# A 31-tap depthwise convolution on TensorE: channels on the partitions, or eight token phases by 16 channels

### What is the reference?

```python
h = rms_norm(x, mix_norm_g)
z = h @ w_in                                   # 1024 -> 2048
lru_x, lru_gate, conf_a, conf_b = split(z)     # 512 channels each
y_lru = rg_lru(causal_dwconv(lru_x, 4 taps)) * gelu(lru_gate)
c = conf_a * sigmoid(conf_b)
c = causal_dwconv(c, conf_conv_w, conf_conv_b) # 31 taps, 512 channels
c = silu(layer_norm(c, conf_ln_g, conf_ln_b))  # over the 512 channels
x = x + concatenate([y_lru, c]) @ w_out
# then x += attention(rms_norm(x), mem); x += gated conv-FFN; final rms_norm
```

### What was edited?

The input of the convolution is stored by token phase, 8 phases of 260 columns. A first change of layout, 64 DMAs within SBUF (32 issued by SP, 32 by ScalarE), makes 32 tiles whose partition is (phase, channel of 16). There a tap is a step between phases and at most some columns, so 5 matmuls with 128x128 matrices do all 31 taps for a tile: 32 tiles in two halves of 130 and 127 columns, 320 matmuls in all instead of 620 of 410 columns. The 32 x 5 matrices are spread from a loaded table by GpSimd (19) and VectorE (13) during the last tiles of the first stage, whose work buffers there rotate over 2 instead of 3 sets. VectorE evicts, ScalarE makes the bfloat16 copy and the squares, and the sums, normalization and SiLU go over half of all tokens at a time. A second change of layout, 128 DMAs issued by SP, 64 for each half, brings the result back to channels on the partitions for the output projection. That works in chunks of 416 or 408 tokens, in the order of the phases; the residual is read and added with a stride.

```diff
+        cinS = WS2[:, 0:4 * 8 * 260].rearrange("p (j q n) -> p j q n", j=4, q=8)
+        cinP = WS0[:, 0:32 * 262].rearrange("p (i n) -> p i n", i=32)
+        mixC = WS0[:, 0:4 * 8 * 258].rearrange("p (j q n) -> p j q n", j=4, q=8)
+        HS = [(0, 130), (130, 257)]
+        WS_ = [0, 52, 104, 155, 206, 257]
...
+        st_of = lambda t: t % 3 if t < 12 else t % 2
+        before = lambda t: t - 3 if t < 14 else t - 2
...
+        TP = list(range(19))
+        TD = {62 + i: [19 + i] for i in range(5)}
+        TD.update({67 + i: [24 + i] for i in range(6)})
+        TD[73] = [30, 31]
+        def spread(h, i, done):
+            v = VW[i // 16][:, 40 * (i % 16):40 * (i % 16 + 1)].rearrange("p (m q o) -> p (m q) o", m=5, o=1)
+            h.tensor_tensor(out=TW[i].rearrange("p (m c) -> p m c", c=16), in0=v.broadcast_to([128, 40, 16]),
+                            in1=m16.rearrange("p (o c) -> p o c", o=1).broadcast_to([128, 40, 16]),
+                            op=ALU.mult).then_inc(done, 1)
...
         def sp_mix(h):
             h.wait_ge(cin_done, 20)
-            h.wait_ge(mixl_done, 20)
-            for c in range(NC):
-                h.dma_start(out=xrb[c], in_=xor_[c]).then_inc(d_xr[c], 16)
+            h.wait_ge(z_mm, len(ZU))
+            for g in range(8):
+                for q in range(0, 8, 2):
+                    h.dma_start(out=cinP[16 * q:16 * q + 16, 4 * g:4 * g + 4, 2:262],
+                                in_=cinS[16 * g:16 * g + 16, :, q, :]).then_inc(d_ci[g // 2], 16)
+            h.wait_ge(cv_mm, 64)
+            for hf, (o, e) in enumerate(HS):
+                for g in range(8):
+                    h.wait_ge(mixc_done, 32 * hf + 4 * g + 4)
+                    for q in range(8):
+                        h.dma_start(out=mixC[16 * g:16 * g + 16, :, q, o:e],
+                                    in_=mx4(g, o, e - o)[16 * q:16 * q + 16, :, :]).then_inc(d_mc[hf], 16)
...
+        def pe_conv(h, B):
+            hf, b = B // 8, B % 8
+            o, e = HS[hf]
+            if hf == 0:
+                if b % 2 == 0:
+                    h.wait_ge(d_ci[b // 2], 256)
+                h.wait_ge(pool_tw, sum(1 for i in TP if i < 4 * b + 4))
+                h.wait_ge(dve_tw, sum(1 for i in range(4 * b + 4) if i not in TP))
             for j in range(4):
-                mm_group(h, PS[j][:, 0:WC], [(DIAG[:, k * 4 + j, :], cinb[:, j, oc(c) + k:oc(c) + k + WC])
-                                             for k in range(31)]).then_inc(cv_mm, 1)
+                i = 4 * b + j
+                if B > 0:
+                    h.wait_ge(ev_done, 4 * (B - 1) + j + 1)
+                mm_group(h, PS[j][:, 0:e - o], [(T5[i][:, m, :], cinP[:, i, o + m + 1:e + m + 1]) for m in range(5)]
+                         ).then_inc(cv_mm, 1)
...
+        def pe_wout(h, c):
+            if c == 0:
+                h.wait_ge(d_wout, 128)
+                h.wait_ge(mixl_done, 20)
+                h.wait_ge(d_mc[0], 1024)
+            if c == 2:
+                h.wait_ge(d_mc[1], 1024)
...
         def act_mix(h):
             h.wait_ge(cin_done, 20)
             h.wait_ge(z_mm, len(ZU))
+            for g in range(8):
+                for q in range(1, 8, 2):
+                    h.dma_start(out=cinP[16 * q:16 * q + 16, 4 * g:4 * g + 4, 2:262],
+                                in_=cinS[16 * g:16 * g + 16, :, q, :]).then_inc(d_ci[g // 2], 16)
+            h.wait_ge(mixl_done, 20)
+            h.wait_ge(g2_mm, N)
+            for B in range(10):
+                act_sums(h, B)
+            act_std(h, 0)
+            for B in range(10, 16):
+                act_sums(h, B)
+            act_silu(h, 0)
+            act_std(h, 1)
+            act_silu(h, 1)
+            cast(h, ("a", 0))
+            for d in (0, 2, 4, 6):
+                act_q(h, 0, d)
```

More of the change, by code:

```diff
@@ L21 @@
 _o = 0
-for _n, _w in (("g1", 8), ("lcw", 16), ("lcb", 4), ("ba", 4), ("bx", 4), ("lam", 4), ("ccw", 124),
-               ("ccb", 4), ("lng", 4), ("lnb", 4), ("g2", 8), ("gm", 8), ("g3", 8), ("fcw", 72),
+for _n, _w in (("g1", 8), ("lcw", 16), ("lcb", 4), ("ba", 4), ("bx", 4), ("lam", 4),
+               ("ccb", 32), ("lng", 32), ("lnb", 32), ("m16", 16), ("bo", 8), ("g2", 8), ("gm", 8), ("g3", 8), ("fcw", 72),
                ("fcb", 24), ("gf", 8), ("mask", 17)):
@@ new lines, in build_nc @@
+        cinP = WS0[:, 0:32 * 262].rearrange("p (i n) -> p i n", i=32)
+        mixC = WS0[:, 0:4 * 8 * 258].rearrange("p (j q n) -> p j q n", j=4, q=8)
+        VW = [rb(39680, 640), xsreg[:, 3328:3968]]
+        m16 = rb(61216, 16)
+        XB16 = X.bitcast(BF16).rearrange("p s n -> p (s n)")
+        TW = [WS1[:, 7488:8128]] + [XB16[:, 24672 + 640 * i:24672 + 640 * (i + 1)] for i in range(15)] \
+            + [rb(56608 + 1280 * i, 640) for i in range(3)] + [xsreg[:, 640 * i:640 * (i + 1)] for i in range(5)] \
+            + [rb(24832 + 1280 * i, 640) for i in range(6)] + [WS0[:, 8384 + 640 * i:8384 + 640 * (i + 1)] for i in range(2)]
@@ new lines, in build_nc @@
+        T5 = [t.rearrange("p (m n) -> p m n", m=5) for t in TW]
+        HS = [(0, 130), (130, 257)]
+        WS0F = WS0.bitcast(F32)
+        cvR, cvRb = rf(33024, 20 * 257).rearrange("p (i n) -> p i n", i=20), rb(33024, 20 * 514).rearrange("p (i n) -> p i n", i=20)
+        cvW = WS0F[:, 4832:4832 + 12 * 257].rearrange("p (i n) -> p i n", i=12)
+        cvWb = WS0[:, 9664:9664 + 12 * 514].rearrange("p (i n) -> p i n", i=12)
+        cv4 = lambda b, o, n: cvR[:, 4 * b:4 * b + 4, o:o + n] if b < 5 else cvW[:, 4 * b - 20:4 * b - 16, o:o + n]
@@ new lines, in build_nc @@
+        cv1 = lambda i, o, n: cvR[:, i, o:o + n] if i < 20 else cvW[:, i - 20, o:o + n]
+        mx4 = lambda b, o, n: cvRb[:, 4 * b:4 * b + 4, 2 * o:2 * o + n] if b < 5 else cvWb[:, 4 * b - 20:4 * b - 16, 2 * o:2 * o + n]
+        mx1 = lambda i, o, n: cvRb[:, i, 2 * o:2 * o + n] if i < 20 else cvWb[:, i - 20, 2 * o:2 * o + n]
+        cvb = [rb(53584 + 1040 * i, 520) for i in range(2)]
+        sqb = [BD[:, 0:520], junk[:, 0:520]]
+        sm3 = WS2.bitcast(F32)[:, 0:780]
+        mean_s, var_s, rstd_s = ([sm3[:, 130 * (2 * a + h):130 * (2 * a + h + 1)] for h in range(2)] for a in range(3))
@@ L127, in build_nc @@
         XF = X[:, :, :].rearrange("p s n -> p (s n)")
-        rsb3 = [XF[:, 16912:17322], WS2.bitcast(F32)[:, 3792:4202]]
-        xrb = [XF[:, 3280 * c:3280 * (c + 1)] for c in range(NC)]
-        XT = [x.rearrange("p (k n) -> p k n", k=8) for x in xrb]
+        rsb3 = [XF[:, 16960:17370], WS2.bitcast(F32)[:, 3792:4202]]
+        XR = XF[:, 0:8 * 2056].rearrange("p (k n) -> p k n", k=8)
+        XT = [XR[:, :, 6 + WC * c:6 + WC * (c + 1)] for c in range(NC)]
         WIN = WS0[:, :].rearrange("p (k n) -> p k n", k=8)
@@ L198, in build_nc @@
         cv_mm, st_mm = sem("cv_mm"), sem("st_mm")
-        cvs_done, sqb_done, cvb_done, std_done = sem("cvs_done"), sem("sqb_done"), sem("cvb_done"), sem("std_done")
+        ev_done, sqb_done, cvb_done, std_done = sem("ev_done"), sem("sqb_done"), sem("cvb_done"), sem("std_done")
+        d_v, d_ci, d_mc = sem("d_v"), [sem("d_ci%d" % i) for i in range(4)], [sem("d_mc%d" % i) for i in range(2)]
+        d_xr67, pad_done = sem("d_xr67"), sem("pad_done")
         mean_done, msq_done, var_done, rstd_done = (sem("mean_done"), sem("msq_done"), sem("var_done"),
@@ L638, in dve_lru @@
         def dve_lru(h):
-            h.wait_ge(pool_init, 6)
+            h.wait_ge(pool_init, 5)
             dve_sq(h, 0)
@@ L680, in dve_lru @@
                     if o == 0:
-                        h.wait_ge(pool_lrus, 2)
+                        h.wait_ge(kv_mm, 8)
                     h.wait_ge(tg_done, o + 1)
                     h.wait_ge(z_mm, u + 1)
-                    oc0 = 416 * (t - NPT)
-                    h.scalar_tensor_tensor(out=cinb[:, j, 30 + oc0:30 + oc0 + W], in0=tgb[:, 0:W], scalar=1.0,
-                                           in1=zbank(u)[:, 0:W], op0=ALU.add, op1=ALU.mult).then_inc(cin_done, 1)
+                    s0 = 52 * (t - NPT)
+                    h.scalar_tensor_tensor(out=cinS[:, j, :, s0:s0 + 52],
+                                           in0=tgb[:, 0:W].rearrange("p (a q) -> p q a", q=8), scalar=1.0,
+                                           in1=zbank(u)[:, 0:W].rearrange("p (a q) -> p q a", q=8),
+                                           op0=ALU.add, op1=ALU.mult).then_inc(cin_done, 1)
                 for s in SCN.get(n, []):
                     dve_scan(h, s)
+                for i in TD.get(n, []):
+                    if i == 19:
+                        h.wait_ge(z_mm, ZU_END[14])
+                        h.wait_ge(d_v, 32)
+                    if i == 24:
+                        h.wait_ge(z_mm, ZU_END[15])
+                    if i == 30:
+                        h.wait_ge(z_mm, len(ZU))
+                    spread(h, i, dve_tw)
                 if j == 2 and NPT <= t + 1 < NT and len(DVE_K(t + 1)) > 0:
@@ L747, in pool_weights @@
             if t == 11:
```

(182 more changed lines are left out.)

107 lines of the change are left out of this document (47 added, 60 removed).

### Where does the old version spend its time?

How to read it: one execution, slowest core, us unless ns; L and a number is a source line. 1 busy time by engine, 2 the same in 40 slices (tenths; PEclk the granted TensorE clock), 3 DMA queues, 4 the chain that set the end, 5 groups by cost and what they waited for, 6 DMA issues and landing times.

```text
span 1500.2 us, 24419 instructions; the slowest of 8 cores (1496.4 to 1500.2 us)
## 1 busy us (share of the span) xinstructions
PE 1294.4 (86%) x7756; PEld 718.0 (48%) x7756; DVE 912.5 (61%) x1635; ACT 656.6 (44%) x1073; POOL 259.6 (17%) x454
## 2 busy tenths in 40 slices
PE   2988889787887299998699968999999999999884
PEld 1544444344443155554456545545555555555452
DVE  2457678775555644454466665766666666666665
ACT  0577786654555232232445443333333333333432
POOL 4222246532220700000100002001010010100111
PEclk7989998999999599999899999999999999999997
DMA  7767731201100291005300005005023050500025
GB/s 111 108 88 113 112 59 24 39 8 24 24 1 1 61 249 29 1 5 81 57 2 1 1 1 78 7 1 85 1 34 51 1 85 1 85 1 1 34 57 135
DMA packets 36683, 69.70 MB, mean 46 GB/s; under 512 B 1616, under 2 KB 27344, under 8 KB 34384
## 3 DMA queue, kind: packets, MB, share of 16 engines
q0 software_dynamic: 30416, 51.19, 22.8%
q1 hardware_dynamic: 6144, 16.95, 4.0%
HBM read 110.93 MB, written 8.39 MB: 80 GB/s over the span
## 4 chain that ended last, share of the span: by engine, by line
PE 64%; DVE 14%; issue 9%; ACT 9%; POOL 2%; DMA 1%; DVEq 1%; ACTq 0%; POOLq 0%
PE ps L220 56%; PE ps L395 2%; DVE R L1493 2%; ACT R L1446 1%; DVE R L1496 1%; DVE WS L622 1%; DVE X L608 1%; PE ps L1009 1%; DMA WS<-w_in 1%; DVE R L1506 1%; ACT R L1452 1%; PE ps L457 1%; PE ps L406 1%; ACT WS L1175 1%; DVE X L1521 1%
## 5 line engine op out<-in xcount | busy, mean ns | idle before, releaser
L220 PE MATMUL ps<-R,WS 128*128 128x410 bf16 (+2 forms) x3584 | 684.2, 345 | 68.6 <-DVE X L1514 14.3
L220 PEld LDWEIGHTS ps<-R,WS 128*128 128x128 bf16 x3584 | 346.7, 99 | 373.5 <-issue 119.2
L220 PE MATMUL ps<-WS 128*128 128x410 bf16 x1388 | 254.2, 339 | 23.2 <-DVE WS L925 23.1
L220 PEld LDWEIGHTS ps<-WS 128*128 128x128 bf16 x1388 | 136.2, 98 | 132.4 <-issue 27.5
L1443 ACT ACTIVATE R<-ps 128x410 f32<-128x410 f32 x120 | 61.4, 512 | 297.6 <-PE ps L220 297.6
L1493 DVE SCALAR_TENSOR_TENSOR R<-R,pvs 128x410 f32<-128x410 f32 x120 | 77.4, 645 | 158.0 <-ACT R L1446 149.3
L1514 DVE TENSOR_TENSOR X<-ps,X 128x410 f32<-128x410 f32 x240 | 129.0, 576 | 2.6 <-PE ps L220 1.2
L220 PE MATMUL ps<-R 128*128 128x512 bf16 (+3 forms) x424 | 106.4, 368 | 8.6 <-DVE R L1283 4.5
L1323 POOL COPY R<-R 128x2 f32<-128x2 f32 x96 | 22.4, 233 | 395.5 <-ACT R L1443 395.5
L1496 DVE SCALAR_TENSOR_TENSOR R<-R,pvs 128x410 f32<-128x410 f32 x120 | 77.5, 646 | 13.2 <-DVE R L1493 0.9
L513 ACT ACTIVATE X<-ps,sm 128x512 f32<-128x512 f32 (+2 forms) x68 | 44.8, 659 | 91.1 <-PE ps L457 90.4
(11 more groups left out here) (185 smaller groups left out, 1561.4 us busy)
## 6 DMA issues: line engine op xcount, KB each, us to landing
WS<-w_up POOLq DMA_DIRECT2D x24, 512.0 KB, 11.9
X<-xor SPq DMA_DIRECT2D x5, 1640.0 KB, 23.4
R<-xpt POOLq DMA_DIRECT2D x8, 1024.0 KB, 10.6
y<-X SPq DMA_DIRECT2D x8, 820.0 KB, 6.2
WS<-w_down POOLq DMA_DIRECT2D x6, 1024.0 KB, 20.7
WS<-w_in POOLq DMA_DIRECT2D x8, 512.0 KB, 14.6
xsreg<-xpt POOLq DMA_DIRECT2D x4, 1024.0 KB, 10.6
WS<-w_kv POOLq DMA_DIRECT2D x8, 512.0 KB, 14.7
```

The costliest lines, as they stand in the source:

```text
L220: ins = h.matmul(out, l, r, start=(i == 0), stop=(i == len(pairs) - 1))
```

### How long did it take before?

| | before |
|---|---|
| time, median of 3 runs | 1504.56 us |
| profiled execution: its own time | 1501.77 us |
| its span, slowest core (all: 1496.4 to 1500.2) | 1500.2 us |
| TensorE (PE) busy | 1294.4 us, 86% |
| VectorE (DVE) busy | 912.5 us, 61% |
| ScalarE (ACT) busy | 656.6 us, 44% |
| GpSimd (POOL) busy | 259.6 us, 17% |
| mean granted TensorE clock, slowest core | 0.947 |

### What was expected?

TensorE bounds the stage between input projection and first attention chunk before the change; after it, two layout changes stand on the path. 1504.6 - 16 (rebuilt stage) + 4 (spreads) = 1492 us, range 1466 to 1528.

### Faster or slower?

New time over old: 1.0144, so slower.

The changed kernel takes 1526.37 us (median of 4 runs) against 1504.55 us: the ratio is 1.0144, 95% interval 1.0109 to 1.018. It is 1.4%, some 22 us, slower; the forecast was 12 us faster, with 1528 us as the upper end of its range. One of the four executions on each side ran in the chip's slower state (1544.97 and 1635.9 us), and the ratio leaves it out: without it the medians are 1504.53 and 1524.24 us.

A forecast was written before the change was run, and what follows sets the result against it.

The forecast's parts named there:

- the price of the copies: Layout changes around the convolution: 1.1 us an issue instead of 0.7, or shared DMA engines; kernel ends at about 1550 us.
- the spreads of VectorE and GpSimd give back some 4 us: Recurrent stage: spreads of the convolution matrices, now done there by VectorE and GpSimd, add some 4 us.
- The rebuilt stage: From the end of the input projection to the end of the query projection: ends at 698 us, against 714 before.
- the 16 forecast: Stage between input projection and first attention chunk: ends at 698 us against 714, 16 us less.
- The convolution: TensorE's convolution: 620 matmuls, 108 us, become 320 of 130 columns near 48 ns each, some 20 us.
- The way back: Second layout change: 128 issues on SP alone, 89 us plus landing, until 647 us; first two projection chunks hide in it.
- the forecast's mechanism: Second layout change: 128 issues in a row on SP at 0.70 us each stand on the path, 89 us.
- its way to the other side: Small copies share DMA engines with loads, or issue costs 1.1 us: 64 us more, about 1550; slower by over 2% 0.17.

### Why was the prediction wrong?

**Main cause.** The kernel is 22 us slower because the recurrent stage, ahead of the one that was rebuilt, ends 27.9 us later (its last square root starts at 528.9 instead of 501.0 us), while the rebuilt stage gains only 11. With the matrix spreads cut to 16 of 640 columns and the outputs read contiguously, both at once, that square root started at 503.3, and the kernel took 1500.96 us, ratio 0.9978 to the kernel before instead of 1.0144. The measured time lies inside the stated range, up to 1528 us, but that is luck: the only reason the forecast gives for a slower kernel is the price of the copies, not this stage.

**The step that failed** was the sentence that the spreads of VectorE and GpSimd give back some 4 us. The delay of that stage, which was this term, is 27.9 us. Its parts, which overlap a little:

- The forecast left out the strided reads. Twenty writes of the gated input and twenty of the recurrent output now read with a step of 8 elements (32 bytes) and take 0.91 us instead of 0.59, which is 12.8 us of VectorE. They stand in the cycle in which each channel tile of the own tokens passes between TensorE, ScalarE and VectorE. With contiguous reads alone the stage ended 9.7 us earlier on the slowest core, 13.4 by the median of the eight cores, and the kernel took 1512.21 us. The delay had reached 5.3 us before any spread was made. The Trainium skill, SBUF — State Buffer, in the section on the DMA port swizzle, says that SBUF is read in lines of 16 bytes and that an access to a new line each time pays a penalty; the direction agrees with 0.91 against 0.59, though other steps were not tried.
- It took GpSimd's work as free. GpSimd has idle time there, but VectorE is slowed beside it: a product with two inputs in SBUF took 2.39 instead of 0.58 us, while an operation with one input in PSUM kept its 0.57. With GpSimd's 19 spreads alone cut, the stage ended 10.5 us earlier and the kernel took 1515.79 us. The Trainium skill, GPSIMD Engine Reference, sections 1 and 2, names this: both engines share their SBUF interfaces, and VectorE's instructions with two SBUF inputs contend. The trace agrees.
- VectorE's 13 spreads, 0.82 us each but for one of 1.89, cost the remaining 4 us of the 14.5 that went when both engines' spreads were cut (1510.52 us). That is as much as the forecast had for the spreads of both engines.

**The rebuilt stage was sized nearly right.** From TensorE's last work ahead of it to the end of the output and query projections it was forecast to take 201 us (497 to 698); it took 205 (524.9 to 730.3), against 217 before (497.1 to 713.8). So 11 us were gained of the 16 forecast. Part of that closeness is luck: a quiet issue was cheaper than forecast, and the first 40 of the way back were dearer.

- The convolution was 108 us of matmuls and is 320 matmuls at 0.057 to 0.065 us, some 20 us, as forecast. TensorE's busy time fell by 69 us and that brought so little because copies took its place on the path: it now waits 71 us for the second change of layout, the way back to channels on the partitions.
- The way back, 128 copies issued by SP, was forecast at 0.70 us an issue, 89 us, and 92 with landing. It took 0.63 us an issue on a quiet queue, 0.89 in the first 40, and 94 us from the first issue to the last landing (584.8 to 678.8). TensorE was idle for 55.2 and 15.7 us of it. With the second half issued by ScalarE, packets unchanged, the second pause went and the kernel took 1510.31 us. So the serial issue was the cause of the second pause, and there the forecast's mechanism is right. For the first half, whose copies did not come back earlier in that run, it is only a part.
- The forecast named contention with the loads as its way to the other side, at 64 us. It is there, though smaller. The last copies of the way in (the first change of layout) took 11.1 us to land instead of 2, and the first 40 issues of the way back 0.89 us each instead of 0.63. By these rows it costs some 10 us in issue and up to 9 in landing, an estimate, since no run took the loads away. It also falls unevenly: on the six cores whose chain holds a copy of the way in that took 11 to 16 us to land the way back began at 584.8 to 590.0 us, on the two without at 579.7 and 582.5. With half of the copies left out on the way back the first half still took 37 us (591.6 to 628.65), of which 20 would be issue at 0.63; that kernel took 1493.13 us.
- Behind the stage 3.4 us were lost that nobody forecast. The load of the first FFN weights now stands behind that of w_o (the matrix of the attention's output), so GpSimd issues five more DMAs (3.8 us) ahead of the scale of the first softmax. This is read from the trace; no run changed that order alone. Another 2.2 us are spread over the attention and the FFN and stay unexplained, as do 2.3 us in the recurrent stage, which bound the cost of rotating over two buffer sets.

### What carries over to other kernels?

When a change removes work from one stage by preparing a layout in another, cost the preparing stage operation by operation. A strided read in the cycle between engines counts in full here (12.8 us of VectorE, 9.7 to 13.4 us of the stage), and what an otherwise idle GpSimd does to VectorE beside it counts too (10.5 us). A change of layout by many small DMAs is a serial term of number times issue time on each queue, 0.63 us here; divide it between queues that are idle at that time. As far as the trace shows, large loads are better kept out of its way. Work taken off TensorE is a gain only as far as nothing else stands on the path in its place.

### What did the runs show of the hardware that was not expected?

- Small copies within SBUF of 16 to 33 KB are issued at 0.63 us each by SP and by ScalarE, and the two queues run side by side at that rate. Each lands in 1.9 to 2.1 us when the DMA engines are less than half busy; beside loads that fill them the issue itself took 0.85 to 0.89 us and the landing 6.8 us (median). The Trainium skill, DMA: Bandwidth & Descriptors, "Issuing engines are not separate DMA queues", says that concurrent issue saves only sequencer time, "which is usually small relative to the DMA itself". Here 64 issues take 40 us beside a landing of 2 us, and two queues instead of one were worth 13.7 us; the measurement decides.
- GpSimd's bf16 product with 640 columns slows VectorE by an amount that depends on the operands: beside two such products operations with two SBUF inputs took 1.81 and 0.86 us longer, one that reads PSUM no longer.
- After the 15.7 us in which TensorE waited for the second half of the way back, 64 projection matmuls took 13.71 us, where the 64 query matmuls and the 64 of the last projection chunk took 22.55 together, that is 11.3 for 64. The granted clock was 0.50, the 1.2 GHz level, from 600 to 640 us, around the first restart, and again from 679 to 683 at the start of this one, which so cost some 2.4 us.
